# The recurrent layer's query projection as one 512-column operand, summed by VectorE, and the block decays in a loop of their own

### What is the reference?

```python
u = h @ w_in                                  # 256x1024 @ 1024x8192, float32
q, fz, i, gate = jnp.split(u, 4, axis=-1)
log_f = jnp.logaddexp(jnp.log(lb), jnp.log1p(-lb) + jax.nn.log_sigmoid(fz))
k = (1.0 - lb) * jax.nn.sigmoid(-fz)
# per head:  S_t = diag(f_t) S_{t-1} + k_t v_t^T,   o_t = S_t^T q_t
o = hgrn2_chunk_scan(qc, kc, vc, bc)
o = o * lax.rsqrt(jnp.mean(o * o, axis=-1, keepdims=True) + EPS) * norm_g
return (o * jax.nn.silu(gate)) @ w_out
```

### Which lines change?

`project` issues three matmuls of 256 columns per 128 rows of weights. `project_wide`, which the kernel already has and uses elsewhere, issues one of 512 columns (the high weight against `XH` and `XL` together) and one of 256 (the low weight against `XH`, into the first half). The query projection now calls it. The two halves of its PSUM bank must then be added: ScalarE copies the second half to `QK`, and VectorE adds the first half to that and frees the bank. The six products of block decays (`DB`), which stood inside the loop over the levels, become a loop of their own, each step waiting for the one before, and `levels` starts after it. VectorE runs the loop after the second half of the previous pair's scores (ahead of it in the second pair).

```diff
+    def decays(self, p):
+        dve, V = self.nc.vector, self.V
+        dve.wait_ge(self.A.h, self.A["factors", p, 1])
+        for l in range(6):
+            blocks = (view(self.DB[l], n, (2, TOK >> l)) for n in range(2))
+            if l:
+                dve.wait_ge(V.h, t)
+            t = V.up(dve.tensor_tensor(self.DB[l + 1][:, :], *blocks, ALU.mult), "decays", p)
     def levels(self, p):
-        dve.wait_ge(self.A.h, self.A["factors", p, 1])
+        dve.wait_ge(V.h, V["decays", p])
...
             n = V.up(dve.tensor_tensor(o, src, dec, ALU.mult), "levels", p)
             if l < 6:
-                blocks = (view(self.DB[l], n, (2, TOK // B)) for n in range(2))
-                V.up(dve.tensor_tensor(self.DB[l + 1][:, :], *blocks, ALU.mult))
                 t = V.up(dve.tensor_tensor(dec, dec, view(self.DB[l], 1, *self.level_dims(l, 2, -1, 0)), ALU.mult))
# pe_hgrn
-                self.project(self.u_query[p], h, h * P, X, KD, self.both_ready("out") if p == h == 0 else None)
+                self.project_wide(self.u_query[p], h, h * P, self.both_ready("out") if p == h == 0 else None)
# act_hgrn
-                self.freed(query, h, act.activation(self.queries_of(QK, h), acc[b][:, 0:TOK].rearrange("p (a t) -> p a t", a=2),
-                                                    ACT.Copy))
+                A.up(act.activation(self.queries_of(QK, h), acc[b][:, TOK:2 * TOK].rearrange("p (a t) -> p a t", a=2),
+                                    ACT.Copy), "query_rest", p, h)
+    def dve_query_of(self, p, h):
+        dve, u, o = self.nc.vector, self.u_query[p], self.queries_of(self.QK[p % 2], h)
+        dve.wait_ge(self.A.h, self.A["query_rest", p, h])
+        main = self.acc[self.tiles_of[u][h][1]][:, 0:TOK].rearrange("p (a t) -> p a t", a=2)
+        self.freed(u, h, dve.tensor_tensor(o, o, main, ALU.add))
# dve_hgrn
             if p:
                 self.lo(self.first(self.u_wide[p - 1], 1) + RING)
+            for h in range(2):
+                self.dve_query_of(p, h)
             self.lo(self.first(query) + RING)
-            if p:
+            if p > 1:
                 self.dve_scores_of(p - 1, 1)
-                if q is not None:
-                    self.dve_heads_low(q, 1)
+            self.decays(p)
+            if p == 1:
+                self.dve_scores_of(0, 1)
+            if q is not None:
+                self.dve_heads_low(q, 1)
+            for h in range(2):
+                self.wait_freed(dve, query, h)
             self.levels(p)
```

### What does the profiler show before the change?

The page is one execution under the profiler, slowest core; times in us unless marked ns, Lnnn a source line. Parts: engine busy times, 40 slices in busy tenths (PEclk is TensorE's granted clock), DMA queues, the critical chain, the costliest instruction groups (busy, mean ns, idle before and its releaser), DMA issues.

```text
span 812.3 us, 12701 instructions
## 1 busy us (share of the span) xinstructions
PE 799.7 (98%) x5059; PEld 685.6 (84%) x5059; DVE 627.7 (77%) x939; ACT 474.9 (58%) x811; POOL 41.5 (5%) x52
## 2 busy tenths in 40 slices
PE   8999999999999999999999999999999999999996
PEld 5999998878988999999987789985576888888885
DVE  6785687646799889799795885998849877767775
ACT  6564444446587868868946552647636655455443
POOL 7010003600000000000000000000000000000000
PEclk9999999999999999999999999999999999999999
DMA  8977897784634443456346772936637565555631
GB/s 290 318 263 232 251 275 223 248 293 137 204 119 141 148 143 128 153 157 207 126 162 227 284 245 94 372 125 232 214 131 249 192 197 169 204 187 178 206 104 52
DMA packets 105701, 160.05 MB, mean 197 GB/s; under 512 B 11317, under 2 KB 74137, under 8 KB 103338
## 3 DMA queue, kind: packets, MB, share of 16 engines
q1 hardware_dynamic: 105354, 158.71, 59.3%
q10 hardware_dynamic: 288, 0.52, 0.2%
HBM read 156.02 MB, written 3.21 MB: 196 GB/s over the span
## 4 chain that ended last, share of the span: by engine, by line
PE 91%; DVE 5%; ACT 2%; DMA 1%; issue 1%; SPq 0%; ACTq 0%; DVEq 0%
PE acc L472 10%; PE acc L474 9%; PE acc L473 9%; PE acc L493 9%; PE acc L524 8%; PE acc L526 8%; PE acc L525 8%; PE acc L494 4%; PE misc L1325 3%; PE misc L2337 3%; PE misc L2339 2%; PE misc L2338 2%; PE misc L923 2%; PE acc L497 1%; DVE w_lo L445 1%; PE misc L650 1%
## 5 line engine op out<-in xcount | busy, mean ns | idle before, releaser
L445 DVE TENSOR_TENSOR w_lo<-raw,w_hi 128x2048 fp32r<-128x2048 f32 x113 | 260.9, 2320 | 56.6 <-ACT w_hi L438 56.3
L438 ACT ACTIVATE w_hi<-raw 128x2048 fp32r<-128x2048 f32 x113 | 215.8, 1912 | 61.1 <-PE acc L526 17.0
L472 PE MATMUL acc<-X,w_hi 128*128 128x256 f32 x592 | 168.9, 285 | 0.0
L474 PE MATMUL acc<-X,w_lo 128*128 128x256 f32 x592 | 167.5, 283 | 0.0
L473 PE MATMUL acc<-X,w_hi 128*128 128x256 f32 x592 | 167.4, 283 | 0.0
L472 PEld LDWEIGHTS acc<-X,w_hi 128*128 128x128 f32 x592 | 113.5, 192 | 4.6 <-issue 3.4
L473 PEld LDWEIGHTS acc<-X,w_hi 128*128 128x128 f32 x592 | 113.5, 192 | 0.3
L474 PEld LDWEIGHTS acc<-X,w_lo 128*128 128x128 f32 x592 | 113.5, 192 | 0.0
L493 PE MATMUL acc<-X,w_hi 128*128 128x512 f32 x308 | 110.3, 397 | 0.0
L494 PE MATMUL acc<-X,w_lo 128*128 128x256 f32 x308 | 86.4, 280 | 0.0
L524 PE MATMUL acc<-w_hi,X 128*128 128x512 f32 (+1 forms) x176 | 68.9, 392 | 0.7 <-DVE w_lo L415 0.5
(11 more groups left out here) (304 smaller groups left out, 1495.2 us busy)
## 6 DMA issues: line engine op xcount, KB each, us to landing
raw<-in_hgrn_w_in_dram SPq DMA_DIRECT2D x32, 1024.0 KB, 5.7
ada_raw<-in_ada_w_dram SPq DMA_DIRECT2D x24, 1024.0 KB, 7.1
raw<-in_ffn_w_up_dram SPq DMA_DIRECT2D x22, 1024.0 KB, 5.1
raw<-in_pool_w_in_dram SPq DMA_DIRECT2D x15, 1024.0 KB, 6.3
raw<-in_ffn_w_down_dram SPq DMA_DIRECT2D x11, 1024.0 KB, 5.0
raw<-in_w_in_dram SPq DMA_DIRECT2D x10, 1024.0 KB, 6.4
raw<-in_pool_w_out_dram SPq DMA_DIRECT2D x8, 1024.0 KB, 5.4
raw<-in_hgrn_w_out_dram SPq DMA_DIRECT2D x8, 1024.0 KB, 5.2
```

The costliest lines, as they stand in the source:

```text
L438: self.hi_done.up(act.activation(self.w_hi[v % RING][:, 0:w], self.raw[j][:, 0:w], ACT.Copy), v)
L445: self.lo_done.up(dve.tensor_tensor(self.w_lo[j][:, 0:w], self.raw[j][:, 0:w], self.w_hi[v % RING][:, 0:w].bitcast(F32), ALU.subtract), v)
L472: pe.matmul(o, wh[:, k, c:c + P], xh[:, k, :], start=k == 0, stop=False)
L474: m = pe.matmul(o, wl[:, k, c:c + P], xh[:, k, :], start=False, stop=k == K - 1)
```

### What were the times without the change?

| | before |
|---|---|
| median of 3 executions | 814.26 us |
| profiled execution, its own time | 813.56 us |
| profiled execution, span of the trace | 812.3 us |
| TensorE matmul (PE) busy | 799.7 us, 98% |
| VectorE (DVE) busy | 627.7 us, 77% |
| ScalarE (ACT) busy | 474.9 us, 58% |
| chain that ended last, by engine | PE 91%, DVE 5%, ACT 2%, DMA 1%, issue 1% |
| granted TensorE clock, mean | 0.998 |

### What happened to the run time?

Change in run time: +0.69%.

| | before | after |
|---|---|---|
| median of 6 executions (lowest to highest) | 814.14 us (813.52 to 815.16) | 819.69 us (818.76 to 821.02) |
| ratio, 95% interval | | 1.0069 [1.0059, 1.0079] |
| profiled execution, own time / span | 813.56 / 812.3 us | 819.63 / 818.2 us |
| TensorE / VectorE busy | 799.7 / 627.7 us | 801.0 / 637.1 us |
| matmuls | 5059 | 4931 |

The kernel takes 819.69 - 814.14 = 5.55 us more, though TensorE runs 128 matmuls fewer.

The account below looks back on a forecast made before the run. The prediction took TensorE to bound the recurrent layer: 814.26 us before, less 1.2 us for sixteen query tiles, with VectorE's added work and the decays' move at nothing in sum, gives about 813.0 us, range 811.2 to 814.8 us.

Parts of the forecast that it names:

- VectorE's added work: Per pair: two additions of about 0.45 us each, plus 0.5 us for decays losing overlap; 1.4 us in all.
- fits into waits: In most pairs VectorE's 1.4 us fits into waits such as the 2.09 us before the masks; nothing in sum.
- The slower way that was named: First and third pairs, little VectorE slack: 1.4 us falls on TensorE twice, 815.9 us; slower by over 0.2%: chance 0.09.
- TensorE's saving: Query projection: 2.80 against 2.87 us a tile; sixteen tiles save 16 x 0.07 = 1.2 us, nearly all reaching the end.
- the decays' place: Second pair: decays ahead of a wait take perhaps 0.9 us off VectorE's chain; first and third lengthen it; nothing in sum.
- the long records of the single matmuls: Query projection: a matmul's length is not its price; three-matmul steps taken at 0.120 us each, same columns to stream.

### Why was the prediction wrong?

The prediction was 813.0 us; the kernel takes 819.69 us, against 814.14 us before.

**The main cause: a PSUM bank freed late, once.** In the second of eight pairs the value projection waits 5.08 us for VectorE's addition of the queries, which now frees the bank that this projection writes. Behind the wait TensorE runs at half its clock for about 4 us, which costs 1.86 us more. TensorE lags by 7.25 us there; the other 0.31 us are 0.06 us of earlier lag and 0.25 us of overlap, as before the change this projection's first matmul began at 220.62 us, ahead of the recorded end of the scores' last one at 220.87 us. With the two additions of that one pair moved ahead of the masks, and everything else of the change kept, the kernel took 812.86 us: the loss is gone, and the change is a gain of 0.15% (ratio to before 0.9985, 95% interval 0.9975 to 0.9994).

**The step that failed** is the sentence that VectorE's added work "fits into waits" in most pairs and comes to nothing in sum. It asked how much work VectorE gains, and whether VectorE has idle time for it. It did not ask what now waits for that work. The diff moves the freeing of the query bank from ScalarE to VectorE; the next user of that bank and VectorE's order ahead of the addition were both to be read in the code. In the second pair alone the previous pair's first scores stand between the forget gates and the values, instead of ahead of the forget gates. So the masks that VectorE does ahead of the addition can only begin when TensorE is already at the value projection. In the other seven pairs no wait of TensorE on the additions shows in the trace.

**The slower way that was named** was the wrong one: that VectorE's 1.4 us a pair would hit TensorE in the first and third pairs, ending at 815.9 us. Up to the wait in the second pair the lag was 0.06 us, and behind it the lag shrinks. The addition that did the harm takes 0.4 us; its two need 0.75 us in a stretch where VectorE had been idle for 2.93 us. Capacity was there, the order was not.

**TensorE's saving was about right for a tile, and is only in part shown for the kernel.** Predicted was 0.07 us for a query tile and 1.2 us for sixteen, nearly all of it reaching the end. The trace has 2.81 us for a tile against 2.87 us, and the lag shrinks by 0.54 us over eight tiles behind the damage, which is 0.07 us for a tile. But the kernel with the additions moved ahead (812.86 us) and the one with the decays' new place alone (813.48 us) differ by the wide projection and its additions, and that is 0.62 us (0.69 us between the means, give or take 0.5 us), about half of the 1.2 us; the spans of their profiled executions differ by 812.1 - 811.1 = 1.0 us. That 812.86 us lies so near the forecast 813.0 us is partly luck: 814.28 - 813.48 = 0.80 us of the gain came from the decays' place, which the forecast put at nothing. The columns streamed are the same in both forms, so the long records of the single matmuls (0.28 and 0.39 us) were rightly not used as prices.

**VectorE's added work was about right in size.** Two additions take 0.75 us (0.9 predicted). The decays by themselves take 1.64 us, while the loop over the levels becomes shorter by 0.9 us, so about 0.7 us are added (0.5 predicted). By busy time VectorE gains 637.1 - 627.7 = 9.4 us, 1.2 us a pair (1.4 predicted).

**The decays' place was put at nothing and is worth up to 1 us.** The prediction saw perhaps 0.9 us for it in the second pair, and set that off against losses in the first and third. With the wide projection but the decays left inside the levels, the kernel took 821.12 us, and the stretch from the second pair's last scores to the fourth pair's first took 45.41 instead of 44.45 us. With the decays alone it took 813.48 us against 814.28 us. In the changed kernel part of this gain was probably only to be had because VectorE did the decays while TensorE was held up. With the additions moved ahead and no hold-up, the decays begin at 227.30 us, the scores end at about 228.3 us, and the masks stand behind the decays until 228.87 us; and with the decays alone the stretch from the second pair's first scores to the fourth pair's first took 52.84 us against 53.19 us before, only 0.35 us less.

Left open is 0.2 us by which the lag grows from the last scores of the layer to the end.

### What carries over to other kernels?

When a change hands a buffer's last reading to another engine, the price is not that engine's time for the reading but the moment at which its order comes to it: list who needs the buffer next, and everything that stands in the new reader's order ahead of the release. Do this for the pair or iteration whose order differs from the rest, since there the slack that all others have can be missing. Put a release that is short ahead of work that itself waits.

### What did the runs show of the hardware?

An idle TensorE lost more than the idle time. It had been busy at clock 1.00 until 220.93 us, was idle for 5.07 us, and then ran at a granted clock of 0.50 from 226.00 to 229.56 us, which is the lower of its two levels, 1.2 GHz against 2.4; a matmul of 512 columns came every 0.43 us instead of every 0.23 us, and 1.86 us were lost on top. With the idle time cut to 2.88 us the profiled execution went on at clock 1.00 and every 0.23 us; other executions of that kernel had mean clocks down to 0.994, and no trace shows where. The Trainium skill's page "TensorE: Matmul & The Clock Gate" (Part 1: The HAM clock gate) says that the array's clock is halved when the engine has been idle and released by activity; the trace agrees, with 0.50 behind the idle stretch and 1.00 afterwards.
